# Six handoffs between the stages of a token stream: the last weight tile is run token tile by token tile, in one block

## The chip, the cores and the metric

The kernel runs on 1 core of one Trainium2 chip. The metric is device time in microseconds (us): the median of several runs, lower is better. Engines: PE (TensorE), DVE (VectorE), ACT (ScalarE), POOL (GpSimd) and SP (SyncE, which issues the DMAs). Each works through its own list of instructions in order.

## What is computed

Two transformer-like networks follow each other on 256 tokens of 1024 features. The change touches only the end of the second network, the "token phase", where the stream `x` passes through five sublayers and their norms:

```
x = ffn_sublayer(x, ...)         # "x00"
x = adaln_out(x, short_conv_mixer(adaln_in(x, ...)), ...)
x = ffn_sublayer(x, ...)         # "x01"
x = ffn_sublayer(x, ...)         # "x10"
x = adaln_out(x, window_attention(adaln_in(x, ...)), ...)
x = ffn_sublayer(x, ...)         # "x11"

def rmsnorm(x, g):  return x * rsqrt(mean(x * x) + RMS_EPS) * g
def adaln_in(x, g, shift, scale):       return rmsnorm(x, g) * (1 + scale) + shift
def adaln_out(x, y, g, gate, weight):   return x + weight * gate * rmsnorm(y, g)
```

Each sublayer thus ends with a norm of its output `y`, a gated add to `x`, and the norm of the new `x`, before the first matrix product of the next one can begin.

## The kernel before

Tokens lie in two tiles of 128 (`TT` = 2; token tile 0 and 1). `x_tok` and `y_tok` hold tokens on the partitions; products of a next stage need features on the partitions, so `token_norm` turns the normed `x` with PE and then modulates it (ACT) and splits it into a rounded and a rest part (DVE: `hT_hi`, `hT_lo`).

Every product is three passes (rounded and rest parts of weights and data). Weights stream by DMA into `raw`, 2 MB tiles in four quarters. ACT rounds a quarter (`split_hi`, line 330), DVE makes the rest (`split_lo`, line 343), and each quarter has one buffer in `w_hi` and `w_lo`: a quarter of the next tile can be rounded only when PE has told that it used the same quarter of the tile before (`section_done`, the signal `used`). `split_ahead` puts this rounding of the next tile into the lists of ACT and DVE; at the last tile of a group the next tile is the first of the next stage, of which ACT rounds three quarters (`HI_EARLY` = 3) and DVE splits two (`LO_EARLY` = 2) at that place of their lists, and the rest in `token_norm`.

A feed-forward sublayer is `token_gate_up` (11 tiles) and `token_down` (6 tiles; the last has 4 rows of 128 where others have 8). The conv and attention sublayers end with `token_out` (2 tiles of 8 rows). In both, each quarter of a tile is multiplied for token tile 0 and then token tile 1, and then signalled as used. When the last tile is done, ACT squares and sums both halves of `y` out of PSUM (`keep_squares`, line 2874), DVE multiplies them by the gate row (`keep_gated`, line 2862), and the two take turns on the banks by semaphores.

Each sublayer is a block of its own (`nc.Block`); a block ends with a barrier over the engines. The next block begins with `token_norm`: DVE sums the squares of both token tiles (line 2844), ACT takes the root (2833) and rounds the fourth quarter of the weights, DVE makes the reciprocal (2849) and adds both token tiles to `x_tok` (2851); ACT squares each (2760) and takes its root (2762), DVE normalises (2789, 2792), PE turns (2737), ACT modulates (2769), DVE splits (2799, 2800), PE begins. In between PE broadcasts the next gate row (1051). `finish` does the sum, root and add for the last sublayer and stores `x`.

There are thus five handoffs from a stage to the next, and the end: x00 to conv, conv to x01, x01 to x10, x10 to attention, attention to x11, x11 to the store. The first, third and fourth follow a down projection, the second and fifth an output projection.

Of the kernel before, what the change touches and what calls it, by code (L numbers as in the profile page):

```python
# [30 lines left out]
P = 128  # L31
# [139 lines left out]
class WeightStream:  # L171
# [57 lines left out]
    def whole_before(self, g):  # L229
        return sum(o.n for o in self.groups if not o.split and o.first < g.first)  # L230

# [176 lines left out]
def _build(nc, ctx, a, out):  # L408
# [386 lines left out]
    def project_down(pe, t, x_parts, unit):  # L795


        for start, n, parts in weights.sections(pe, t, t % 2, t // 2):
            for m in range(TT):
                for c in range(n):  # L800
                    group, row = divmod(8 * t + start + c, FC)
                    mm = product(pe, ps[:, unit + group, m * 512:(m + 1) * 512],
                                 [x[:, row, m * P:(m + 1) * P] for x in x_parts],
                                 [w_[:, c, :] for w_ in parts], False, row == 0, row == FC - 1)
            weights.section_done(mm)

# [1913 lines left out]
    def token_norm(parts_y, scale, shift, gain, full, gate):  # L2720
# [5 lines left out]
        def register(block):  # L2726
            split_first = weights.first_tile(weights.group()) if parts_y else None

            @block.tensor
            def _(pe):  # L2730
# [9 lines left out]
                pe.wait_ge(x_normed.sem, x_normed.at(1))  # L2740
                for c in range(KC):
# [9 lines left out]
            def _(act):  # L2751
                if parts_y:
                    root_of_sums(act)
                weights.split_hi(act, split_first, range(HI_EARLY, QUARTERS))
                s_ = Steps(act, act_step)
                for t in range(TT):
                    if parts_y:

                        act.wait_ge(x_added.sem, x_added.at(t + 1))
# [3 lines left out]
                                   bias=eps[:], scale=1.0 / D).then_inc(x_rooted.sem, 1)  # L2763

# [12 lines left out]
            def _(dve):  # L2777
                v = Steps(dve, vec_step)
                if parts_y:
                    sum_squares(dve, parts_y)  # L2780
                gate_columns(dve, *gate)
                dve.scalar_tensor_tensor(out=scol[:], in0=scale, scalar=1.0, in1=gain,
                                         op0=ALU.add, op1=ALU.mult).then_inc(cols_ready.sem, 1)
                if parts_y:
                    add_scaled(dve, v)
                for t in range(TT):

                    dve.wait_ge(x_rooted.sem, x_rooted.at(t + 1))
                    v.link(dve.reciprocal(stat[:, 12 + t:13 + t], stat[:, 10 + t:11 + t]))
                    for part in range(1 + t):  # L2790
# [4 lines left out]
                           .then_inc(x_normed.sem, 1)  # L2795
                for pair in range(KC // 2):
# [8 lines left out]
            if parts_y:  # L2805
                sums_done()
# [22 lines left out]

    def root_of_sums(act):  # L2830

        act.wait_ge(y_summed.sem, y_summed.at(1))
        act.activation(stat[:, 2:4], stat[:, 0:2], ACT.Sqrt, bias=eps[:], scale=1.0 / D) \  # L2833
           .then_inc(y_rooted.sem, 1)

    def sums_done():
        y_summed.base += 1
        y_rooted.base += 1
        x_added.base += TT

    def sum_squares(dve, parts_y):

        sums = stat[:, 32:40].rearrange("p (t g) -> p t g", g=4)[:, :, 0:parts_y]
        dve.tensor_reduce(stat[:, 0:2], sums, AX_X, ALU.add).then_inc(y_summed.sem, 1)  # L2844

    def add_scaled(dve, v):

        dve.wait_ge(y_rooted.sem, y_rooted.at(1))
        v.link(dve.reciprocal(stat[:, 4:6], stat[:, 2:4]))  # L2849
        for t in range(TT):  # L2850
            dve.scalar_tensor_tensor(out=x_tok[:, t, :], in0=y_tok[:, t, :],  # L2851
                                     scalar=stat[:, 4 + t:5 + t], in1=x_tok[:, t, :],
                                     op0=ALU.mult, op1=ALU.add).then_inc(x_added.sem, 1)
# [72 lines left out]
    def token_down(block, name, hff):  # L2926
# [14 lines left out]
        def _(pe):  # L2941
            for t in range(DOWN_TILES):
# [3 lines left out]
                project_down(pe, t, parts, 2)  # L2946
# [19 lines left out]
        y_squared.base += 2 * TT  # L2966
        y_gated.base += 2 * TT
        weights.end()

# [44 lines left out]
    def token_out(block, name, h, ready=None):  # L3014

        weights.begin(name)

# [5 lines left out]
        def _(pe):  # L3023
            for t in range(2):
                project_tokens(pe, t, tiles_of(2 + t), h, arrive=None if t else ready)

        @block.scalar
        def _(act):
            load_root_table(act)
            for t in range(2):  # L3030
                split_ahead(act=act, tile=(t, t, 0), quarters=range(HI_EARLY if t else QUARTERS))
                product_wait(act, t)
                keep_squares(act, 2 + t, t, 512)

        @block.vector
        def _(dve):
            for t in range(2):
                split_ahead(dve=dve, tile=(t, t, 0), quarters=range(LO_EARLY if t else QUARTERS))
                product_wait(dve, t)
                keep_gated(dve, 2 + t, t, 512)  # L3040
        y_squared.base += 2 * TT
        y_gated.base += 2 * TT
        weights.end()

# [37 lines left out]
    def finish(parts_y):  # L3082

        with nc.Block(no_gpsimd_drain=True) as block:  # L3084
            @block.scalar
            def _(act):
                root_of_sums(act)

            @block.vector
            def _(dve):  # L3090
                sum_squares(dve, parts_y)
                add_scaled(dve, Steps(dve, vec_step))

            @block.sync
            def _(sp):
                for t in range(TT):

                    sp.wait_ge(x_added.sem, x_added.at(t + 1))
                    sp.dma_start(out[0, t * P:(t + 1) * P, :], x_tok[:, t, :]) \
                      .then_inc(stored.sem, 16)  # L3100
                sp.wait_ge(stored.sem, 16 * TT)
        sums_done()
# [12 lines left out]
    def enter(parts_y, l, k, gain, weight):  # L3115

        (full,) = carve((KC, SEQ))
        return token_norm(parts_y, mod_cols(l, k + 1, 0), lambda c: modcol[:, l, k * KC + c, 0:1],
# [3 lines left out]
    def ffn(name, parts_y, l, k, gain):  # L3122
# [6 lines left out]
        with nc.Block(no_gpsimd_drain=True) as block:  # L3129
            entry = entered if parts_y is None else enter(parts_y, l, k, gain, 0.5)  # L3130
            token_gate_up(block, name, hff, silu, prod, entry)
            token_down(block, name, hff)
        return 2
# [207 lines left out]
    def conv(before):  # L3341
# [3 lines left out]
        with nc.Block(no_gpsimd_drain=True) as block:  # L3345
            ready = token_conv(block, b_gate, u, up, y, yT, enter(before, 0, 3, 2, 1.0))
            token_out(block, "convout_x", yT, ready)
        return 2
# [81 lines left out]
    def queries_and_keys(block, qk, rot, vx, qkT, cos, sin, tmp, band, sink, entry):  # L3430
# [25 lines left out]
        def _(sp):  # L3456
            sp.dma_start(cos, a["k_cos"]).then_inc(loaded.sem, 16)
# [263 lines left out]
    for l in range(DEPTH):  # L3721
# [69 lines left out]

    left = ffn("x00", None, 0, 0, 0)
    left = conv(left)
    left = ffn("x01", left, 0, 6, 4)
    left = ffn("x10", left, 1, 0, 0)
    begin_stretch("attention", 14592, 0)
    entry = enter(left, 1, 3, 2, 1.0)
    scores, qk, rot, vx, qkT, cos, sin, tmp, band, sink, less_sink, pT = carve(
        (2, 2, 512), (TT, 24, HD), (TT, 24, HD), (TT, 256), (12, SEQ), (TT, 2, 16), (TT, 2, 16),
        (8 * 32,), (TT, P), (NQ,), (NQ,), (2, 2, 4, P))  # L3800
    with nc.Block(no_gpsimd_drain=True) as block:
        rotate_late = queries_and_keys(block, qk, rot, vx, qkT, cos, sin, tmp, band, sink, entry)
# [83 lines left out]
```

## Time and profile before

| | |
|---|---|
| median of 3 runs | 3528.63 us (3527.3 to 3529.12) |
| the profiled execution, its own time | 3527.4 us |
| its span, first to last instruction | 3525.6 us |
| mean granted clock of TensorE | 0.914 of full speed |
| PE busy over the span | 2891.5 us (82%) |
| DVE, ACT, POOL busy | 2344.4 us (66%), 1049.6 us (30%), 964.9 us (27%) |

The token phase fills roughly the last three tenths of the span. Busy time of PE counts broadcasts and turns too, and a matmul is as busy at half the clock as at full.

### The profile page before, as it was taken

How to read it: one execution, taken by the hardware profiler on the slowest of the kernel's cores; microseconds unless marked ns; L12 is line 12 of the kernel's file. 1: busy time of each engine (PE TensorE's matmuls, PEld its weight loads, DVE VectorE, ACT ScalarE, POOL GpSimd, SP SyncE). 2: the span in 40 equal slices, each digit the busy share in tenths (PEclk: the TensorE clock that was granted, in tenths of full speed). 3: DMA queues.
4: the chain of work that ended last, by engine and by line, in shares of the span. 5: the costliest groups of instructions: out<-in, count | busy, mean ns of one | idle time of the engine just before them, and what ended most of it. 6: DMA issues, size and time to landing. Idle time of an engine off the chain costs nothing. (4 is left out here: it accounts for less than half of the span.)

```text
span 3525.6 us, 42284 instructions
## 1 busy us (share of the span) xinstructions
PE 2891.5 (82%) x15924; PEld 2234.5 (63%) x15924; DVE 2344.4 (66%) x3769; ACT 1049.6 (30%) x1550; POOL 964.9 (27%) x1028
## 2 busy tenths in 40 slices
PE   7898679946499678898599625777899999999999
PEld 6687368445286228596287212222798898997897
DVE  4657966688777766657966886565555655557654
ACT  3544110010110114443200101111444554546653
POOL 0000054564544560000344567777000000000000
PEclk9999789978799899999699857999999999999999
DMA  7754999999999994746999999999454455553253
GB/s 280 290 206 173 422 396 423 422 403 383 357 410 421 370 401 157 273 156 255 406 410 422 388 399 405 418 403 419 148 186 157 154 183 175 169 177 122 84 181 129
DMA packets 225456, 1034.14 MB, mean 293 GB/s; under 512 B 29256, under 2 KB 32408, under 8 KB 167192
## 3 DMA queue, kind: packets, MB, share of 16 engines
q0 software_dynamic: 147456, 536.94, 38.2%
q1 hardware_dynamic: 77848, 495.17, 37.9%
q8 instruction: 97, 1.59, 0.2%
q14 instruction: 55, 0.45, 0.0%
HBM read 1030.96 MB, written 1.05 MB: 293 GB/s over the span
## 5 line engine op out<-in xcount | busy, mean ns | idle before, releaser
L343 DVE TENSOR_TENSOR w_lo<-raw,w_hi 128x1024 fp32r<-128x1024 f32 (+1 forms) x460 | 551.7, 1205 | 504.9 <-ACT w_hi L330 503.8
L2152 POOL DMA_INDIRECT arena_layer<-in_peer_u,arena_layer x512 | 481.4, 940 | 1222.1 <-DVE arena_layer L2062 757.5
L2218 DVE CUSTOM_DVE_ANT_0 arena_layer<-arena_layer,ps 128x1024 f32<-128x1024 f32 x512 | 606.0, 1218 | 150.5 <-DMA arena_layer<-in_peer_u,arena_layer 126.1
L330 ACT ACTIVATE w_hi<-raw 128x1024 fp32r<-128x1024 f32 (+1 forms) x460 | 479.0, 1044 | 654.9 <-PE ps L772 652.2
L772 PE MATMUL ps<-hT_hi,w_hi 128*128 128x256 f32 x2240 | 642.6, 287 | 22.2 <-DVE hT_lo L2800 6.1
L772 PE MATMUL ps<-hT_lo,w_hi 128*128 128x256 f32 x2240 | 640.3, 286 | 0.0
L772 PE MATMUL ps<-hT_hi,w_lo 128*128 128x256 f32 x2240 | 640.0, 286 | 0.0
L2214 DVE SCALAR_TENSOR_TENSOR ps<-arena_layer,ps 128x1024 f32<-128x1024 f32 x344 | 443.2, 1288 | 234.4 <-DMA arena_layer<-in_peer_v,arena_layer 221.7
L2152 POOL DMA_INDIRECT arena_layer<-in_peer_v,arena_layer x512 | 483.2, 944 | 279.1 <-DVE ps L2214 148.8
L772 PEld LDWEIGHTS ps<-hT_hi,w_hi 128*128 128x128 f32 x2240 | 437.0, 195 | 25.1 <-issue 25.1
L772 PEld LDWEIGHTS ps<-hT_lo,w_hi 128*128 128x128 f32 x2240 | 437.0, 195 | 0.0
L772 PEld LDWEIGHTS ps<-hT_hi,w_lo 128*128 128x128 f32 x2240 | 436.6, 195 | 0.0
L2252 PE MATMUL ps<-arena_layer,parts_context 128*128 128x512 f32 x672 | 329.9, 616 | 94.9 <-DMA arena_layer<-in_peer_v,arena_layer 91.6
L2252 PEld LDWEIGHTS ps<-arena_layer,parts_context 128*128 128x128 f32 x672 | 115.8, 191 | 305.7 <-issue 263.6
L772 PE MATMUL ps<-parts_context,w_whole 128*128 128x256 f32 x1216 | 271.4, 386 | 45.2 <-PEq L998 45.2
L772 PE MATMUL ps<-parts_context,raw 128*128 128x256 f32 x1280 | 279.8, 381 | 12.0 <-PEq L998 12.0
L772 PEld LDWEIGHTS ps<-parts_context,w_whole 128*128 128x128 f32 x1216 | 235.7, 194 | 79.3 <-issue 46.1
L772 PEld LDWEIGHTS ps<-parts_context,raw 128*128 128x128 f32 x1280 | 244.3, 191 | 45.8 <-issue 12.4
L772 PE MATMUL ps<-w_hi,parts_ffn_x 128*128 128x512 f32 x704 | 220.5, 394 | 0.0
L772 PEld LDWEIGHTS ps<-w_hi,parts_ffn_x 128*128 128x128 f32 x704 | 132.4, 188 | 30.5
L772 PE MATMUL ps<-w_whole,parts_context 128*128 128x512 f32 (+1 forms) x352 | 146.5, 576 | 0.0
L772 PE MATMUL ps<-w_lo,parts_ffn_x 128*128 128x512 f32 x352 | 138.9, 395 | 0.0
(398 smaller groups left out, 3155.4 us busy)
## 6 DMA issues: line engine op xcount, KB each, us to landing
raw<-in_ffn_w_gu SPq DMA_DIRECT2D x122, 1024.0 KB
raw<-in_ffn_w_down SPq DMA_DIRECT2D x54, 1024.0 KB
raw<-in_w_ada SPq DMA_DIRECT2D x48, 1024.0 KB
raw<-in_w_in SPq DMA_DIRECT2D x44, 1024.0 KB
raw<-in_w_mod SPq DMA_DIRECT2D x40, 1024.0 KB
w_whole<-in_w_mod SPq DMA_DIRECT2D x32, 1024.0 KB
w_whole<-in_ffn_w_gu SPq DMA_DIRECT2D x32, 1024.0 KB
raw<-in_conv_w_in SPq DMA_DIRECT2D x18, 1024.0 KB
```

Of the source, the lines that this page charges most:

```text
L330: act.activation(self.hi[:, k, 0:g.chunks(t)[k] * g.cols], self.part(g, t, slot, k // 2, g.starts(t, k), g.starts(t, k + 1)), ACT.Copy).th ...
L343: dve.tensor_tensor(self.lo[:, k, 0:n], self.part(g, t, slot, k // 2, g.starts(t, k), g.starts(t, k + 1)), self.hi[:, k, 0:n].bitcast(F32) ...
L772: mm = pe.matmul(out_, stay, move, start=start and n == 0, stop=stop and n == len(combos) - 1, skip_group_check=True)
L2152: gp.indirect_dma_start(self.grow[:, slot % GR, :], None, self.tables[slot // half_way], bass.IndirectOffsetOnAxis(ap=self.index[:, k:k + ...
L2214: dve.scalar_tensor_tensor(out=self.tile, in0=row, scalar=cell, in1=self.tile, op0=ALU.mult, op1=ALU.add) \
L2218: dve.tensor_tensor_reduce(row, row, self.tile, 1.0, 0.0, ALU.mult, ALU.add, cell).then_inc(row_used.sem, 1)
L2252: mm = pe.matmul(ps[:, t, cols], self.diagonals[:, side, r, :], self.grow[:, k % GR, cols], start=opens and r == 0, stop=True, skip_group_ ...
```

## The change

All stages of the token phase go into one block, without barriers between them. The last tile of each down and output projection is multiplied for token tile 0 over all four quarters and then for token tile 1 (`project_down_by_token`, `project_by_token`); a quarter is signalled as used only in the second round. A new class `Tail` holds what follows: squares, sum, root, gate, reciprocal and add, each for one token tile. `token_norm` calls it in the lists of ACT and DVE; after an output projection (`early`) token tile 0 is also squared and normalised before token tile 1's work. ACT rounds the fourth quarter of the next weights after the squares of the new `x`, where it did so before them. PE also waits for the gating before it turns, and SP waits for the first normed tile before it loads the tables of the attention stage, since buffers are now shared without a barrier.

```diff
+    def project_down_by_token(pe, t, x_parts, unit, first):
+        for m in range(TT):
+            for start, n, parts in weights.sections(pe, t, t % 2, t // 2):
+                for c in range(n):
...
+                if m == TT - 1:
+                    weights.section_done(mm)
+            if m == 0:
+                mm.then_inc(first.sem, 1)
...
+    class Tail:
+        def __init__(self, g, width, early, both_done):
+            self.g, self.width, self.early = g, width, early
+            first, self.both_done = first_summed.at(1), both_done
+            self.first_done = lambda eng: eng.wait_ge(first_summed.sem, first)
+        def square(self, act, t):
+            (self.both_done if t else self.first_done)(act)
...
+            act.activation(rows[:, 1 + t, 0:self.width], self.place(t), ACT.Square,
+                           accum_out=stat[:, 32 + 4 * t + self.g:33 + 4 * t + self.g]) \
+               .then_inc(y_squared.sem, 1)
+        def root(self, act, t):
+            act.wait_ge(y_summed.sem, y_summed.at(t + 1))
+            act.activation(stat[:, 2 + t:3 + t], stat[:, t:t + 1], ACT.Sqrt, bias=eps[:],
+                           scale=1.0 / D).then_inc(y_rooted.sem, 1)
+        def sum_and_gate(self, dve, t):
+            at, cols = 32 + 4 * t, slice(self.g * self.width, (self.g + 1) * self.width)
+            dve.wait_ge(y_squared.sem, y_squared.at(t + 1))
+            dve.tensor_tensor(stat[:, t:t + 1], stat[:, at:at + 1], stat[:, at + 1:at + 2],
+                              ALU.add).then_inc(y_summed.sem, 1)
+            dve.tensor_tensor(y_tok[:, t, cols], self.place(t), rows[:, 0, cols],
+                              ALU.mult).then_inc(y_gated.sem, 1)
+        def add(self, dve, v, t):
+            dve.wait_ge(y_rooted.sem, y_rooted.at(t + 1))
+            v.link(dve.reciprocal(stat[:, 4 + t:5 + t], stat[:, 2 + t:3 + t]))
+            dve.wait_ge(y_gated.sem, y_gated.at(t + 1))
+            dve.scalar_tensor_tensor(out=x_tok[:, t, :], in0=y_tok[:, t, :],
+                                     scalar=stat[:, 4 + t:5 + t], in1=x_tok[:, t, :],
+                                     op0=ALU.mult, op1=ALU.add).then_inc(x_added.sem, 1)
...
                 pe.wait_ge(x_normed.sem, x_normed.at(1))
+                pe.wait_ge(y_gated.sem, y_gated.at(TT))
...
+                tail.square(act, 0)
+                tail.root(act, 0)
+                if tail.early:
+                    square_x(0)
+                tail.square(act, 1)
+                tail.root(act, 1)
+                if not tail.early:
+                    square_x(0)
+                square_x(1)
+                weights.split_hi(act, split_first, range(HI_EARLY, QUARTERS))
...
+                tail.sum_and_gate(dve, 0)
+                tail.add(dve, v, 0)
+                if tail.early:
+                    normalise(0)
+                tail.sum_and_gate(dve, 1)
+                tail.add(dve, v, 1)
+                if not tail.early:
+                    normalise(0)
+                normalise(1)
...
-        finished = {FC // 8: 0, DOWN_TILES - 1: 1}
+        finished = {FC // 8: 0}
...
+        tail = Tail(1, width, False, weights.product_waiter(last))
...
-                project_down(pe, t, parts, 2)
+                if t == last:
+                    project_down_by_token(pe, t, parts, 2, first_summed)
+                else:
+                    project_down(pe, t, parts, 2)
...
+        tail = Tail(1, 512, True, weights.product_waiter(1))
...
+            project_tokens(pe, 0, tiles_of(2), h, arrive=ready)
+            project_by_token(pe, 1, tiles_of(3), h, first_summed)
...
             for t in range(2):
                 split_ahead(act=act, tile=(t, t, 0), quarters=range(HI_EARLY if t else QUARTERS))
-                product_wait(act, t)
-                keep_squares(act, 2 + t, t, 512)
+                if t == 0:
+                    product_wait(act, t)
+                    keep_squares(act, 2, 0, 512)
...
+    def finish(block, tail):
+        @block.scalar
+        def _(act):
+            for t in range(TT):
+                tail.square(act, t)
+                tail.root(act, t)
+        @block.vector
+        def _(dve):
+            v = Steps(dve, vec_step)
+            for t in range(TT):
+                tail.sum_and_gate(dve, t)
+                tail.add(dve, v, t)
...
+            sp.wait_ge(x_normed.sem, x_normed.at(1))
             sp.dma_start(cos, a["k_cos"]).then_inc(loaded.sem, 16)
...
     with nc.Block(no_gpsimd_drain=True) as block:
+        tail = ffn(block, "x00", None, 0, 0, 0)
+        tail = conv(block, tail)
+        tail = ffn(block, "x01", tail, 0, 6, 4)
+        tail = ffn(block, "x10", tail, 1, 0, 0)
...
+        tail = token_out(block, "attn_o", hT, ready)
+        finish(block, ffn(block, "x11", tail, 1, 6, 4))
```

## Rows read from the trace of the kernel before

**Rows 1.** Busy time by engine, last 1025.6 us; columns: stretch, length, each engine, granted clock.

```profile
2500.00:3525.60 1025.60, 986.08 (x6898) 907.41 (x6896) 594.43 (x748) 522.66 (x699) 0.00 (x0) 0.99 0.47 157
```

**Rows 2.** The same view, five handoffs, last product's end to the next stage's first product.

```profile
2681.50:2691.85 10.35, 4.74 (x32) 3.94 (x33) 7.56 (x16) 7.74 (x18) 0.00 (x0) 0.88 0.32 108
2787.67:2798.22 10.55, 5.07 (x32) 4.27 (x33) 7.56 (x16) 7.74 (x18) 0.00 (x0) 0.86 0.32 102
...
3188.37:3199.57 11.20, 6.71 (x32) 6.18 (x33) 7.56 (x16) 7.74 (x18) 0.00 (x0) 0.70 0.38 118
...
sum 52.79, PE 26.63 PEld 23.20 DVE 37.80 ACT 38.72 POOL 0.00; mean PE 5.33 PEld 4.64 DVE 7.56 ACT 7.74 POOL 0.00
```

**Rows 3.** Timeline of ACT, first handoff; columns: start us, us, instruction, what ended idle.

```profile
2677.39 1.06 ACT L330 ACTIVATE w_hi<-raw 128x1024 fp32r<-128x1024 f32 x1 [0.82 <-PE ps L772]
...
2680.19 1.06 ACT L330 ACTIVATE w_hi<-raw 128x1024 fp32r<-128x1024 f32 x1 [0.39 <-PE ps L772]
2681.50 0.60 ACT L2874 ACTIVATE rows<-ps 128x512 f32<-128x512 f32 x1 [0.26 <-PE ps L772]
2682.00 0.19 ACT L2874 ACTIVATION_READ_ACCUMULATOR rows<-ps 128x1 f32 x1
...
2683.50 0.29 ACT L2833 ACTIVATE stat<-stat,eps 128x2 f32<-128x2 f32 x1 [0.58 <-DVE stat L2844]
2683.70 1.04 ACT L330 ACTIVATE w_hi<-raw 128x1024 fp32r<-128x1024 f32 x1
...
2686.72 1.04 ACT L2760 ACTIVATE rows<-x_tok 128x1024 f32<-128x1024 f32 x1
...
2687.89 0.29 ACT L2762 ACTIVATE stat<-stat,eps 128x1 f32<-128x1 f32 x1
2689.50 1.02 ACT L2769 ACTIVATE arena_conv_x<-ps,modcol,scol 128x256 f32<-128x256 f32 x2 [1.32 <-PE ps L2737]
```

**Rows 4.** Timeline of DVE, the same handoff.

```profile
2676.60 0.69 DVE L343 TENSOR_TENSOR w_lo<-raw,w_hi 128x512 fp32r<-128x512 f32 x1 [2.04 <-ACT w_hi L330]
...
2681.51 1.41 DVE L2862 TENSOR_TENSOR y_tok<-ps,rows 128x512 f32<-128x512 f32 x2 [0.46 <-PE ps L772]
2683.30 0.16 DVE L2844 TENSOR_REDUCE stat<-stat 128x2 f32<-128x4 f32 x1 [0.39 <-PEq L3129]
...
2683.82 0.17 DVE L2849 RECIPROCAL stat<-stat 128x2 f32<-128x2 f32 x1 [0.21 <-ACT stat L2833]
2684.02 2.48 DVE L2851 SCALAR_TENSOR_TENSOR x_tok<-y_tok,stat,x_tok 128x1024 f32<-128x1024 f32 x2
...
2687.05 0.75 DVE L2792 TENSOR_SCALAR y_tok<-x_tok,stat 128x1024 f32<-128x1024 f32 x1
```

**Rows 5.** Timeline of PE, the same handoff: broadcast of the gate row, turns.

```profile
2683.59 2.05 PE L1051 MATMUL ps<-ident,bcol 128*128 128x128 f32 x16 [2.12 <-DVE bcol L2705]
2687.86 2.69 PE L2737 MATMUL ps<-ident,y_tok 128*128 128x128 f32 x16 [2.22 <-DVE y_tok L2792]
```

**Rows 6.** Timeline of ACT, output projection ahead of the second handoff.

```profile
2772.76 2.94 ACT L330 ACTIVATE w_hi<-raw 128x1024 fp32r<-128x1024 f32 x3
...
2784.98 1.06 ACT L330 ACTIVATE w_hi<-raw 128x1024 fp32r<-128x1024 f32 x1 [1.75 <-PE ps L772]
```

**Rows 7.** Timeline of ACT and of DVE at the end.

```profile
3517.40 0.60 ACT L2874 ACTIVATE rows<-ps 128x512 f32<-128x512 f32 x1 [4.93 <-PE ps L772]
...
3519.92 2.48 DVE L2851 SCALAR_TENSOR_TENSOR x_tok<-y_tok,stat,x_tok 128x1024 f32<-128x1024 f32 x2
```

**Rows 8.** Busy time and clock, first products after the first three handoffs (columns as Rows 1).

```profile
2691.85:2696.23 4.38, 4.38 (x20) 4.38 (x21) 4.28 (x8) 2.31 (x5) 0.00 (x0) 0.50 0.00 0
...
sum 11.61, PE 11.60 PEld 11.61 DVE 11.37 ACT 8.54 POOL 0.00; mean PE 3.87 PEld 3.87 DVE 3.79 ACT 2.85 POOL 0.00
```

**Rows 9.** Timeline of SP and DVE in the attention stage: weight loads after the tables', first use.

```profile
3191.92 13.35 SPq L270 DMA_DIRECT2D raw<-in_attn_w_qkv  x2
...
3213.52 0.42 DVE L3371 TENSOR_TENSOR arena_attention<-arena_attention 128x256 f32<-128x256 f32 x1 [0.47 <-ACT arena_attention L3493]
```

More of the change, by code:

```diff
@@ L2724, in token_norm @@
+    def token_norm(tail, scale, shift, gain, full, gate):
         normed = y_tok
         def register(block):
-            split_first = weights.first_tile(weights.group()) if parts_y else None
+            split_first = weights.first_tile(weights.group())
             @block.tensor
@@ L2778, in _, with normalise @@
                 v = Steps(dve, vec_step)
[L2779 to L2786, printed above, removed]
+                def normalise(t):
                     dve.wait_ge(x_rooted.sem, x_rooted.at(t + 1))
@@ L2795, in _ @@
                            .then_inc(x_normed.sem, 1)
+                gate_columns(dve, *gate)
+                dve.scalar_tensor_tensor(out=scol[:], in0=scale, scalar=1.0, in1=gain,
+                                         op0=ALU.add, op1=ALU.mult).then_inc(cols_ready.sem, 1)
+                tail.sum_and_gate(dve, 0)
[7 more added lines that the diff above has]
+                normalise(1)
                 for pair in range(KC // 2):
@@ L2828, in load_root_table @@
         act.activation(stat[:, 60:61], eps[:], ACT.Sqrt)
[L2830 to L2853, printed above, removed]
     def keep_gated(dve, u, g, width):
@@ L3080, in context_add, with _ @@
         act_ready.base += 1
[L3082 to L3102, printed above, removed]
+    def finish(block, tail):
[10 more added lines that the diff above has]
+                tail.add(dve, v, t)
+        @block.sync
+        def _(sp):
+            for t in range(TT):
+                sp.wait_ge(x_added.sem, x_added.at(t + 1))
+                sp.dma_start(out[0, t * P:(t + 1) * P, :], x_tok[:, t, :]) \
+                  .then_inc(stored.sem, 16)
+            sp.wait_ge(stored.sem, 16 * TT)
     def mod_cols(l, k, s):
@@ L3128, in ffn @@
         silu, prod = carve((2, 512), (2, 512))
[L3129 to L3133, printed above, removed]
+        entry = entered if tail is None else enter(tail, l, k, gain, 0.5)
+        token_gate_up(block, name, hff, silu, prod, entry)
+        return token_down(block, name, hff)
     def context_ffn(name, l, k, gain, experts, heads):
@@ L3339, in token_conv, with conv @@
         return ready
-    def conv(before):
+    def conv(block, tail):
         begin_stretch("conv_x", 8208, 2 * KC * SEQ)
@@ L3344, in conv @@
         yT = carve((KC, SEQ), (KC, SEQ), of=parts)
[L3345 to L3348, printed above, removed]
+        ready = token_conv(block, b_gate, u, up, y, yT, enter(tail, 0, 3, 2, 1.0))
+        return token_out(block, "convout_x", yT, ready)
     def context_conv(experts):
```

66 lines of the change are left out of this document (35 added, 31 removed).

## The prediction

> **What bounds the kernel now.** I read the views in this order: busy time of the token phase, the five handoffs, then the timelines of ACT, DVE and PE through one handoff. In the last 1025.6 us PE is busy for 986 us [rows 1], so inside a stage nothing on ACT, DVE or the DMA queues decides; they are busy 522 to 594 us and hide. What PE does not fill lies in the handoffs. From the end of a stage's last product (called T; I take the start of the first square, which PE releases) to the first product of the next stage take 52.79 us in all five, 10.55 us or less in four, 11.20 in the fourth [rows 2]; PE's busy time there is only broadcast and turns. Inside, DVE works 7.56 and ACT 7.74 us: a chain that goes to and fro between them.
>
> In the first handoff the reader should follow that chain in [rows 3, 4]. T is 2681.50. ACT squares a half in 0.50 us and reads the sum 0.19 us later, twice; DVE gates both halves in 1.41 us. Then comes the block's end: the sum at 2683.30 waits 0.39 us for a sequencer, not for data. Sum to root is 0.20 us, root to reciprocal 0.32, reciprocal to add 0.20, two adds 2.48 (one 1.28, the second begins 1.20 after the first). The square of the second token tile begins at 2686.72, T + 5.22; from there on (square and its root 1.17 apart, normalise, turn, modulate at 2689.50, split, first product) the order is unchanged, so what the change does to the chain is read at this one point. ACT's list matters: the three roundings of the next weights stand ahead of the squares, at 2677.39, one between, and 2680.19, each released by PE [rows 3].
>
> **The change, part by part.** All times are relative to T.
>
> Down projections (handoffs 1, 3, 4). The three roundings and the square at T are 1.37 us apart on average ((2681.50 - 2677.39) / 3), so the last tile takes 5.48 us. Run by token tile, tile 0 is summed at -2.74. But a quarter counts as used only in the second round: at -2.06, -1.37, -0.69 and 0, where the first three were -4.11, -2.77 and -1.31. The roundings are still in ACT's list ahead of the new square of token tile 0. Back to back they come 0.94 apart ((2.94 - 1.06) / 2, [rows 6]): -2.06, -1.12, -0.18, and ACT is free at +0.76. The square thus starts after T, not at -2.74.
> - Square of tile 0: 0.76, its sum readable 1.45. DVE's sum 1.49, root 1.69, done 2.01. DVE gates in between from 1.56, and the next instruction can follow 0.60 later: reciprocal 2.16, add 2.36, done 3.64.
> - Square of tile 1: right after the root, 1.89 to 2.58. DVE's sum stands behind the add: 3.56, gate 3.63, root 3.76 to 4.08, reciprocal 4.23, add 4.43, done 5.71.
> - ACT squares the new tile 0 from 3.96, its root at 5.14 (done 5.43), and tile 1 at 5.75. DVE's normalise of tile 0 (5.83 to 6.58) is done before it is needed.
> So 5.75 instead of 5.22: +0.53 us each, although the barrier has gone. Gates and squares, which ran side by side, now stand one after the other.
>
> Output projections (handoffs 2, 5). Quarters are twice as long: the last rounding came at 2784.98, 2.69 before that handoff's square at 2787.67 [rows 2, 6]. By token tile, the third is released at about -1.37, so ACT is free at -0.42; tile 0 was summed at -5.5, so most of that time is lost to the queue. Same steps: sum 0.31, root 0.51, reciprocal 0.98, add 1.18 to 2.46. Here tile 0 goes on: square of new `x` 2.50, root 3.68, normalise 4.21. Only then comes tile 1 in both lists: square 3.88, sum 4.88 (behind the normalise on DVE), gate 4.95, root 5.08, reciprocal 5.55, add 5.75 to 7.03, square of new tile 1 at 7.07. So +1.85 us each.
>
> The end. No next weights are rounded after x11, so ACT is free, and tile 0 is added by +0.13. Square of tile 1 at 0, sum 0.73, root 0.93, reciprocal 1.40, add 1.60 to 2.88. Before, the second add ended at 3519.92 + 2.48 = 3522.40, T + 5.00 with T = 3517.40 [rows 7]. Gain 2.12 us; the store follows as before.
>
> Edits at no cost, with their cover. The fourth rounding moves behind the squares: 1.04 us in ACT's 1.32 us of idle time before the modulations [rows 3]; with that gone up to 1.04 per handoff would show. The last tile needs its fourth quarter 2.06 us into the tile (2675.99 + 2.06 = 2678.05); it is split by 2677.29 [rows 4], 0.76 to spare. PE's extra wait for the second gate ends at 4.6 after down projections, before tile 0 is normalised, and at 5.64 after output projections, where the second normalise is far later. SP's wait for the first normed tile puts four table loads, and behind them the weight loads that began at 3191.92, some 5 us later; the tables are first used at 3213.52 [rows 9], 21.6 us after the start of those loads. Fewer barriers on other engines gain nothing beyond the 0.39 already counted.
>
> Chain in sum: 3 x 0.53 + 2 x 1.85 - 2.12 = +3.2 us.
>
> The clock. After the first three handoffs the first products run at 0.50 granted clock, 1.2 instead of 2.4 GHz, for 4.38 us and 11.61 us in all [rows 8]: half of it, 5.8 us, is lost, 2.19 in the first handoff. The fourth shows it as 0.85 us of slow turns, the second 0.20 more [rows 2]. Together 6.85 us, 1.37 per handoff; the fifth paid nothing. Before that fall PE had stood still for 2.12 us ahead of the broadcast and 2.22 behind it [rows 5]. Now gate columns are made before the sums, so the broadcast comes earlier (+1.5 after a down, about 0 after an output projection), and the turn no earlier: pauses of 3.0 us, or of 3.6 and 2.6 us. What this costs no row of before shows. Bounds: nothing at any handoff (-6.85), or 2.19 + 0.85 = 3.04 at all five (+8.35). I take the price of the first handoff at all five, since its pauses are nearest to the new ones: 10.95, or 4.1 more than now. The Trainium skill (TensorE: Matmul & The Clock Gate, section "What's actually happening") has the low clock as the default that activity lifts, which speaks against a change that lengthens pauses; by that rule every handoff starts slow and the sum is the forecast, by the rows' own mean of 1.37 it would be 3531.8. Mean clocks of 0.88, 0.86 and 0.70 [rows 2] agree with it in part.
>
> Total: +3.2 + 4.1 = +7.3 us on the profiled execution's own 3527.4 (span 3525.6), so 3534.7. That execution is 1.2 below the median of the runs, to which the same difference gives 3528.63 + 7.3, 3536.
>
> **Rivals.**
> - The clock costs what it does now, because falls go on coming at some handoffs and not at others: only the chain counts, +3.2, 3531.8. For it: two of five handoffs pay nothing in their first products now. Against it: the longer pauses.
> - Token tile 0 really runs beneath tile 1's products (the other side). Place: ACT's list at the roundings. If they did not stand in front, the square of the last `x` tile would come at 2.92 after every handoff, 2.30 sooner than now: 5 x 2.30 + 2.12 = 13.6 us gained, 3515. It decides from where tile 0's square starts: the chain is even with before at +0.23 after down and at -2.27 after output projections (0.76 - 0.53, -0.42 - 1.85). Against it: ACT works in list order in every row, and the third release is fixed by PE.
> - The change does nothing that can be seen, handoffs 10.4 to 11.2 as now and only the end's 2.12 gained: 3526.5. It would need the queue to cost 0.5 to 1.9 less than I count.
>
> **How the numbers follow.** About 0.2% (7.06 us, 3521.6 to 3535.7) is what a measurement here can tell. Longer chain and dearer clock: 0.58, its own range 3533 to 3541 (the upper end is 3.2 + 8.35 on the median, rounded up), of which 0.50 slower and 0.08 same, below 3535.7. Clock as now: 0.26, same. Nothing to be seen: 0.08, same. Tile 0 beneath: 0.08, faster. The likeliest gives 3536. The range for 8 in 10 reaches down to the clock as now with some luck in it, 3528, and up to 3541. Slower 0.50, same 0.42, faster 0.08.
>
> **What would show it.** In the profile after: three roundings directly ahead of the first square on ACT, that square at about T + 0.8 after down and T - 0.4 after output projections; squares of the second new tile at T + 5.75 and T + 7.1; handoffs of about 10.9 and 12.2 us or more, with half clock in or before the first products of nearly all; the end 2.1 us shorter. I am wrong if a square of token tile 0 starts right after its 2.74 or 5.5 us, if handoffs after output projections are under 11.5, or if PE waits for weights in the second round.

## The result, and the profile after

The changed kernel takes 3542.1 us (median of 6 runs) where the kernel before takes 3528.88 beside it; ratio 1.0031, interval 1.0021 to 1.0041. In a second series it took 3537.55 (11 runs) against 3529.34; ratio 1.0018, 1.0009 to 1.0027. So it is slower, by 6 to 11 us by these ratios; the medians themselves lie 13.2 and 8.2 us apart. One run of 6050.65 us among those of the old order of products below, and one of 3738.72 among those of before beside it, are left out of the ratios.

The profiled execution of after took 3541.49 us, span 3539.7, mean granted clock 0.911. From the end of the first sublayer's last product (T of the first handoff) to the end of the span it is 3539.7 - 2687.50 = 852.2 us, before 3525.6 - 2681.50 = 844.1 [rows 2]: 8.1 us more, and this is what the change touches. The other 6 us of the profile lie ahead of T: 4.9 of them ahead of the token phase, in code that is the same in both kernels. Runs of this one kernel lie 9 us apart in the second series (3532.8 to 3541.8), and I take those 6 us for that scatter. Some 3 of them are clock: ahead of T after spent 580.3 us at half clock, before 573.4, and the other profiles below lie between 563 and 584.

The five handoffs in the busy-time view of after (columns: stretch, length, busy time of PE, its weight loads, DVE, ACT and POOL, granted clock, DMA share, GB/s); they answer to [rows 2]:

```profile
2687.50:2699.06 11.56, 5.73 (x32) 5.16 (x33) 8.84 (x20) 8.77 (x21) 0.00 (x0) 0.76 0.28 94
2794.97:2807.50 12.53, 5.69 (x33) 4.76 (x32) 7.37 (x16) 7.70 (x19) 0.00 (x0) 0.67 0.26 84
2998.15:3009.72 11.57, 5.73 (x34) 5.17 (x33) 8.85 (x20) 8.78 (x21) 0.00 (x0) 0.76 0.29 97
3200.01:3210.98 10.97, 4.24 (x32) 3.60 (x33) 8.85 (x20) 8.78 (x21) 0.00 (x0) 1.00 0.18 41
3330.17:3342.72 12.55, 5.74 (x32) 4.80 (x32) 7.36 (x16) 7.72 (x19) 0.00 (x0) 0.70 0.26 84
sum 59.18, PE 27.12 PEld 23.50 DVE 41.28 ACT 41.74 POOL 0.00; mean PE 5.42 PEld 4.70 DVE 8.26 ACT 8.35 POOL 0.00
```

59.18 us instead of 52.79. From here on T is the end of the last product itself. For before, T of [rows 2] is the start of the first square, 0.04 us later, so on the same T its handoffs take 53.0 us and its second new square comes at T + 5.26. The fourth had the full clock (1.00) all the way: 10.97 us is the length that the order of the work sets after a down projection. The first and third are 0.6 longer by turns at half clock.

The stretches at half clock that follow, same view and columns, against [rows 8]:

```profile
2699.06:2703.68 4.62, 4.62 (x21) 4.62 (x22) 4.52 (x8) 2.31 (x5) 0.00 (x0) 0.50 0.00 0
2807.50:2812.90 5.40, 5.40 (x25) 5.40 (x26) 5.21 (x8) 3.58 (x6) 0.00 (x0) 0.50 0.01 3
3009.72:3014.30 4.58, 4.58 (x21) 4.58 (x22) 4.48 (x8) 3.58 (x6) 0.00 (x0) 0.50 0.00 0
3210.98:3215.00 4.02, 4.02 (x18) 3.31 (x19) 3.92 (x7) 3.22 (x6) 0.00 (x0) 1.00 0.54 214
3342.72:3348.80 6.08, 6.08 (x28) 6.08 (x29) 5.21 (x8) 4.17 (x7) 0.00 (x0) 0.50 0.00 0
```

Four handoffs are followed by 4.62 + 5.40 + 4.58 + 6.08 = 20.68 us at 0.50, of which half, 10.3 us, is lost; before it was 11.61 and 5.8. The fourth paid nothing.

ACT's timeline of after, first and second handoff (T = 2687.50 and 2794.97), against [rows 3, 6]:

```profile
2685.51 2.95 ACT L335 ACTIVATE w_hi<-raw 128x1024 fp32r<-128x1024 f32 x3 [2.91 <-PE ps L777]
2688.37 0.57 ACT L2755 ACTIVATE rows<-ps 128x512 f32<-128x512 f32 x1
...
2689.46 0.58 ACT L2755 ACTIVATE rows<-ps 128x512 f32<-128x512 f32 x1
...
2693.34 1.06 ACT L2823 ACTIVATE rows<-x_tok 128x1024 f32<-128x1024 f32 x1 [0.34 <-DVE x_tok L2776]
...
2694.72 1.04 ACT L335 ACTIVATE w_hi<-raw 128x1024 fp32r<-128x1024 f32 x1
2696.71 1.47 ACT L2843 ACTIVATE arena_conv_x<-ps,modcol,scol 128x256 f32<-128x256 f32 x3 [0.95 <-PE ps L2802]
...
2793.68 1.06 ACT L335 ACTIVATE w_hi<-raw 128x1024 fp32r<-128x1024 f32 x1 [0.37 <-PE ps L777]
2794.65 0.58 ACT L2755 ACTIVATE rows<-ps 128x512 f32<-128x512 f32 x1
...
2797.55 1.06 ACT L2823 ACTIVATE rows<-x_tok 128x1024 f32<-128x1024 f32 x1 [1.71 <-DVE x_tok L2776]
...
2798.93 0.58 ACT L2755 ACTIVATE rows<-ps 128x512 f32<-128x512 f32 x1
...
2802.11 1.06 ACT L2823 ACTIVATE rows<-x_tok 128x1024 f32<-128x1024 f32 x1 [1.71 <-DVE x_tok L2776]
```

After the down projection three roundings (L335) stand back to back and tile 0's square (L2755) comes directly behind them, at T + 0.87, with no idle time in front: it waits for its place in the list. The second new square (the later L2823) is at T + 5.84. After the output projection the order is tile 0's square, tile 0's new square, and only then tile 1's square (2798.93, although its product was done at 2794.97); the second new square is at T + 7.14.

PE's timeline of after, broadcast and turns of the same two handoffs, against [rows 5]:

```profile
2689.10 2.05 PE L1070 MATMUL ps<-ident,bcol 128*128 128x128 f32 x16 [1.60 <-DVE bcol L2724]
2694.22 3.67 PE L2802 MATMUL ps<-ident,y_tok 128*128 128x128 f32 x16 [3.07 <-DVE y_tok L2859]
...
2794.80 1.95 PE L1070 MATMUL ps<-ident,bcol 128*128 128x128 f32 x16
2800.82 1.94 PE L2802 MATMUL ps<-ident,y_tok 128*128 128x128 f32 x8 [4.07 <-DVE y_tok L2769]
2804.36 1.97 PE L2802 MATMUL ps<-ident,y_tok 128*128 128x128 f32 x8 [1.60 <-DVE y_tok L2859]
```

The last column shows PE's pauses: 3.07 us behind the broadcast after a down projection, 4.07 and 1.60 after an output projection. In the latter, 1.94 us for eight turns shows the clock already down; at the fourth handoff, at full clock, eight turns take 1.09 us.

The end, ACT and DVE of after, against [rows 7]:

```profile
3533.70 0.60 ACT L2755 ACTIVATE rows<-ps 128x512 f32<-128x512 f32 x1 [1.56 <-PE ps L777]
...
3535.29 1.28 DVE L2776 SCALAR_TENSOR_TENSOR x_tok<-y_tok,stat,x_tok 128x1024 f32<-128x1024 f32 x1
```

The second add ends at 3536.57, 2.87 us after PE releases the square; before it was 5.00.

### The profile page after: what moved, and what is told of

It reads as the page before. It is cut to its first block and busy times, and to the rows that moved or that the text cites. A ratio compares the mean times of both kernels' runs of the same rounds, so it can differ in the third digit from the quotient of the medians.

```text
span 3539.7 us, 42235 instructions
## 1 busy us (share of the span) xinstructions
PE 2897.2 (82%) x15924; PEld 2233.8 (63%) x15924; DVE 2344.4 (66%) x3781; ACT 1049.8 (30%) x1556; POOL 965.5 (27%) x1028
## 3 DMA queue, kind: packets, MB, share of 16 engines
HBM read 1030.96 MB, written 1.05 MB: 292 GB/s over the span
## 5 line engine op out<-in xcount | busy, mean ns | idle before, releaser
L335 ACT ACTIVATE w_hi<-raw 128x1024 fp32r<-128x1024 f32 (+1 forms) x460 | 478.2, 1043 | 667.4 <-PE ps L777 664.4
L777 PE MATMUL ps<-hT_hi,w_hi 128*128 128x256 f32 x2240 | 644.5, 288 | 19.8 <-PEq L2366 5.9
```

What stands on the lines that cost most here:

```text
L335: act.activation(self.hi[:, k, 0:g.chunks(t)[k] * g.cols], self.part(g, t, slot, k // 2, g.starts(t, k), g.starts(t, k + 1)), ACT.Copy).th ...
L777: mm = pe.matmul(out_, stay, move, start=start and n == 0, stop=stop and n == len(combos) - 1, skip_group_check=True)
```

## The experiments

T is in each the end of a stage's last product. "Second new square" is ACT's square of token tile 1 of the new `x`. "Lost" is half of the time at 0.50 granted clock in the 12 us behind the start of a next stage's first product, summed over the five handoffs, in the profiled execution, one profile of each kernel. Ratios are to runs of the kernel before in the same series: 3528.88 us beside the first row of after; 3530.2 us beside tile 0 not carried on first, the old order, squares ahead and after with pauses filled; 3529.34 us beside the other four.

| kernel | median us | ratio, interval | five handoffs us | lost us |
|---|---|---|---|---|
| before | 3528.88 | | 53.0 | 5.8 |
| after | 3542.1 | 1.0031 (1.0021 to 1.0041) | 59.2 | 10.3 |
| after, again | 3537.55 | 1.0018 (1.0009 to 1.0027) | 58.8 | 7.9 |
| token tile 0 not carried on first | 3530.97 | 1.0004 (0.9995 to 1.0013) | 53.9 | 5.6 |
| old order of products | 3537.75 | 1.0023 (1.0014 to 1.0032) | 57.9 | 6.0 |
| neither: block and serial halves alone | 3532.28 | 1.0008 (0.9999 to 1.0017) | 53.8 | 8.6 |
| squares ahead of the roundings | 3520.85 | 0.9976 (0.9967 to 0.9985) | 41.1 | 8.4 |
| after, pauses filled | 3533.0 | 1.0012 (1.0003 to 1.0021) | 60.9 | 0 |
| before, pauses filled | 3527.28 | 0.9992 (0.9983 to 1.0001) | 53.9 | 0 |
| squares ahead, pauses filled | 3511.42 | 0.9950 (0.9937 to 0.9963) | 40.4 | 0 |

Half is somewhat too much. The same stage, from its first product to the next T, in after and in after with pauses filled (columns as above):

```profile
2807.50:2998.15 190.65, 190.65 (x1320) 178.70 (x1320) 101.96 (x108) 91.19 (x99) 0.00 (x0) 0.99 0.52 176
2798.66:2986.95 188.29, 188.29 (x1323) 176.35 (x1321) 101.70 (x108) 91.00 (x98) 0.00 (x0) 1.00 0.53 178
```

This stage lost 2.36 us, where half of its 5.40 us at 0.50 is 2.70. The five stages behind the handoffs together take 777.9 us in each of the three kernels with filled pauses, 782.9 in before, 787.0 and 784.9 in the two profiles of after. By these lengths before lost 5.0 us to the clock and after 9.1 and 7.0. With them the account from T of the first handoff to the end closes: handoffs +6.2, stages +4.1, the end (last product to last instruction) -2.2, together +8.1 us for after; +5.9, +2.0 and -2.2, together +5.7, for its second profile.

**Token tile 0 not carried on first after output projections.**

```diff
-        tail = Tail(1, 512, True, weights.product_waiter(1))
+        tail = Tail(1, 512, False, weights.product_waiter(1))
```

> The changed kernel, but after output projections token tile 0 is no longer squared and normalised ahead of token tile 1's sum, gate and add. Theory 'chain': in handoffs 2 and 5 the square of the second new tile moves from T + 7.1 to T + 4.6, handoffs from 12.5 to about 10 us, 5 us less than the changed kernel in all (ratio to before about 1.0017). Rival 'pauses': the clock is the larger cost and PE pauses as long; handoffs shorten but half clock stays in all of them, under 3 us gained. Rival 'elsewhere': the time was lost ahead of the token phase, nothing changes (1.003).

Handoffs 2 and 5 in the busy-time view of this kernel:

```profile
2787.08:2797.13 10.05, 4.86 (x33) 4.06 (x32) 7.28 (x16) 7.61 (x19) 0.00 (x0) 0.83 0.34 107
...
3320.13:3330.19 10.06, 5.16 (x34) 4.45 (x32) 7.28 (x16) 7.62 (x19) 0.00 (x0) 0.83 0.30 105
```

The second new square of the second handoff (T = 2787.08):

```profile
2791.74 1.06 ACT L2823 ACTIVATE rows<-x_tok 128x1024 f32<-128x1024 f32 x1 [0.34 <-DVE x_tok L2776]
```

12.5 became 10.05: 5 us for one word, as the chain has it, and the second new square moved from T + 7.14 to T + 4.66. The kernel as a whole gained more than those 5 us in its profile because the clock also cost 4.7 us less. The next runs speak against this part being the edit's doing: with tile 0 carried on first the clock cost 6.0 in one of them, without it 8.6 in another. Beside the second series of after the ratio fell from 1.0018 to 1.0004, 4.9 us.

**Old order of products in the last tiles; the block, the serial halves and the early tile 0 stay.**

```diff
-            first, self.both_done = first_summed.at(1), both_done
-            self.first_done = lambda eng: eng.wait_ge(first_summed.sem, first)
+            self.first_done = self.both_done = both_done
...
-                if t == last:
-                    project_down_by_token(pe, t, parts, 2, first_summed)
-                else:
-                    project_down(pe, t, parts, 2)
+                project_down(pe, t, parts, 2)
...
-            project_by_token(pe, 1, tiles_of(3), h, first_summed)
+            project_tokens(pe, 1, tiles_of(3), h)
```

> The changed kernel with the last tiles multiplied in the old order (each quarter for both token tiles, then signalled as used); Tail, its order and the one block stay. Theory 'chain': ACT is free of the roundings at T, so down handoffs lose the wait (second new square at T + 5.0, 0.8 earlier, three times), output handoffs keep their long chain (T + 7.5, 0.4 later, twice), and the end loses its 2.1: together about even with the changed kernel (1.003). Rival 'order of the products': if the new product order is what costs, back to before (1.000).

Handoffs after down projections took 10.59, 10.76 and 10.76 us, those after output projections 12.90 both. The second new square came at T + 5.03 after the first down projection, 0.81 sooner than with the new order, and at T + 7.52 in the second handoff, 0.38 later than with it; these two squares (T = 2689.35 and 2793.79):

```profile
2694.38 1.06 ACT L2821 ACTIVATE rows<-x_tok 128x1024 f32<-128x1024 f32 x1 [0.34 <-DVE x_tok L2775]
...
2801.31 1.06 ACT L2821 ACTIVATE rows<-x_tok 128x1024 f32<-128x1024 f32 x1 [1.71 <-DVE x_tok L2775]
```

So multiplying by token tile costs where the roundings come close together and gives little where they don't; the big price after output projections is another part's.

**The block and the serial halves alone** (the edit before this one, and the one word of the first).

> One block and the serial squares, sums, roots and adds alone: old order of products in all last tiles, and after output projections token tile 0 is not carried on first. With the barrier gone and the halves one after the other the second new square should come at T + 5.0 in all five handoffs (5.22 before), handoffs 10.6 to 10.8 as after down projections in the run with the old order; the end as before. So 1 us more or less than before plus what the clock does by chance (0 to 10 us, 5.8 before): ratio 1.000. Rival: the barrier's going is worth nothing and the serial chain costs 0.5 per handoff, 1.001; or the loss of 10 us belongs to the one block itself and stays, 1.003.

All five handoffs took 10.74 to 10.77 us, and the second new square of the second handoff was at 2793.74, T + 5.02: ACT's timeline of this kernel, tile 0's square and the two new squares:

```profile
2788.75 0.60 ACT L2754 ACTIVATE rows<-ps 128x512 f32<-128x512 f32 x1 [1.63 <-PE ps L777]
...
2791.94 1.04 ACT L2821 ACTIVATE rows<-x_tok 128x1024 f32<-128x1024 f32 x1
...
2793.74 1.06 ACT L2821 ACTIVATE rows<-x_tok 128x1024 f32<-128x1024 f32 x1 [0.34 <-DVE x_tok L2775]
```

What the block gains and what the serial halves cost nearly cancel (5.26 before, 5.02 now); no run has one without the other. With the two runs above and after this makes a square of four: carrying tile 0 on first costs 7.14 - 4.66 = 2.48 us with the new order and 7.52 - 5.02 = 2.50 with the old. The parts add up: block and serial halves 5 x -0.24, the order of products 3 x 0.81 after down and 2 x -0.37 after output projections, tile 0 first 2 x 2.49, the end -2.13, together +3.3 us; squares and end of after itself give +3.4. The clock cost 8.6 us here, with neither of the changed orders.

**Squares ahead of the roundings.** The three roundings and two splits of the next weights move from in front of tile 0's square into gaps behind it.

```diff
-                            quarters=range(HI_EARLY if t == last else QUARTERS))
+                            quarters=range(0 if t == last else QUARTERS))
...
                 tail.square(act, 0)
                 tail.root(act, 0)
+                weights.split_hi(act, split_first, (0,))
                 if tail.early:
                     square_x(0)
+                    weights.split_hi(act, split_first, (1,))
                 tail.square(act, 1)
...
                 square_x(1)
-                weights.split_hi(act, split_first, range(HI_EARLY, QUARTERS))
+                done = 2 if tail.early else 1
+                weights.split_hi(act, split_first, (done,))
...
                     ins.then_inc(pair_modulated.sem, 1)
+                weights.split_hi(act, split_first, range(done + 1, QUARTERS))
...
                 if tail.early:
+                    weights.split_lo(dve, split_first, (0,))
                     normalise(0)
...
+                if not tail.early:
+                    weights.split_lo(dve, split_first, (0,))
...
-                weights.split_lo(dve, split_first, range(LO_EARLY, QUARTERS))
+                    if pair:
+                        weights.split_lo(dve, split_first, (pair,))
...
```

> The changed kernel with the three early roundings (ACT) and two splits (DVE) of the next weights taken from ahead of token tile 0's square and put into the gaps of the chain behind it. Theory 'queue': token tile 0's work then runs beneath token tile 1's products, the second new square comes at about T + 2.9 in all five handoffs, handoffs about 8.1 us, 13 us less than before (0.996). Rival 'pauses': handoffs shrink, but half clock follows each and takes up to 3 us back each: 0.998 to 1.000. Rival 'elsewhere': 1.003.

ACT's timeline of this kernel, first handoff (T = 2684.21), and its handoffs in sum:

```profile
2681.48 0.60 ACT L2755 ACTIVATE rows<-ps 128x512 f32<-128x512 f32 x1 [2.16 <-PE ps L777]
...
2682.59 1.04 ACT L335 ACTIVATE w_hi<-raw 128x1024 fp32r<-128x1024 f32 x1
2684.25 0.60 ACT L2755 ACTIVATE rows<-ps 128x512 f32<-128x512 f32 x1 [0.61 <-PE ps L777]
...
2687.17 1.06 ACT L2823 ACTIVATE rows<-x_tok 128x1024 f32<-128x1024 f32 x1 [0.34 <-DVE x_tok L2776]
```

```profile
sum 41.12, PE 22.39 PEld 18.74 DVE 28.47 ACT 32.64 POOL 0.00; mean PE 4.48 PEld 3.75 DVE 5.69 ACT 6.53 POOL 0.00
```

Tile 0's square now begins at T - 2.73, released by PE, and the rest of its chain runs under tile 1's products. The second new square is at T + 2.96. Each handoff is 8.1 to 8.3 us, 18 less in sum than in after, and the kernel beats both. The moved roundings cost nothing that shows: PE's first products begin right behind DVE's split of the new `hT`, and with the pauses filled (below) the five stages are as long as in the other filled kernels. DVE's two splits moved together with ACT's three roundings, so how much of the 18 us either list would give alone is not shown. But the clock cost 8.4 us, more than before's 5.8.

**After, with PE's pauses filled.** Idle products of 128 columns, whose PSUM nobody reads, between PE's instructions in a handoff.

```diff
+                def fill(n):
+                    for _ in range(n):
+                        pe.matmul(ps[:, 0, 0:P], ident[:], ident[:], start=True, stop=True)
...
+                fill(20)
                 pe.wait_ge(x_normed.sem, x_normed.at(1))
                 pe.wait_ge(y_gated.sem, y_gated.at(TT))
                 for c in range(KC):
                     turn(0, c)
+                if tail.early:
+                    fill(12)
...
                     mm.then_inc(pair_turned.sem, 1)
+                fill(10)
```

> The changed kernel with idle matmuls on PE in the pauses of each handoff: 20 of 128 columns behind the broadcast, 12 between the turns after output projections, 10 behind the turns; they write a part of PSUM that nobody reads. Theory 'clock': half clock goes from the first products (10 us lost there in the changed kernel's trace), handoffs keep their 11.6 and 12.5 us: 7 to 10 us less than the changed kernel (1.0005 to 1.001). Rival 'chain alone': the falls of the clock come anyway or the fillers delay the turns: no gain (1.003 or more).

The first handoff in the busy-time view of this kernel:

```profile
2680.29:2692.14 11.85, 10.25 (x93) 10.25 (x93) 9.04 (x20) 8.97 (x21) 0.00 (x0) 1.00 0.28 91
```

The granted clock was 1.00 in all five handoffs and in all first products; nothing was lost. The handoffs grew by 1.7 us in sum, to 11.85 after down projections, where the order of the work alone sets 10.97, and 12.7 after output projections: the filling delays the turns. From T of the first handoff to the end this profile is 7.3 us shorter than after's. Ratio 1.0012 against 1.0031 and 1.0018 of after: the clock's part is of the size of several us, but an interval of 0.1% on either side does not fix it.

**Squares ahead, with pauses filled.** The same filling, sized to the shorter gaps: 8 behind the broadcast after down projections, 10 between the turns after output projections, 7 behind the last turn.

> The squares-first version plus idle products of 128 columns on PE, whose PSUM nobody reads: 8 behind the broadcast after down projections, 10 between the turns of the two token tiles after output projections, 7 behind the last turns. If the two costs (ACT's queue, the clock) add up, the handoffs stay at 8.1 to 8.3 us and the 8.4 us lost to half clock there goes: 3520.9 - 8.4 = 3512.5, ratio 0.995. Rival: in the shorter handoffs the idle products stand in front of turns and take back a part, handoffs 8.6 or more, 3515 or more. Second rival: the shorter pauses are not what lowers the clock there, and it stays at 3520, 0.9975.

First and second handoff in the busy-time view of this kernel, and the first products behind the first:

```profile
2682.25:2690.33 8.08, 7.32 (x62) 6.73 (x62) 6.53 (x14) 7.06 (x16) 0.00 (x0) 1.00 0.01 3
2784.19:2792.27 8.08, 7.61 (x66) 7.22 (x66) 4.42 (x10) 5.72 (x13) 0.00 (x0) 1.00 0.00 1
...
2690.33:2694.33 4.00, 4.00 (x33) 4.00 (x34) 3.93 (x6) 4.00 (x7) 0.00 (x0) 1.00 0.25 51
```

All handoffs 8.08 or 8.09, full clock throughout. Beside the version without filling the ratio goes from 0.9976 to 0.9950, 9.2 us, in two series; between the two profiles, from T of the first handoff to the end, it is 8.4 us, 7.7 by the lengths of the stages and 0.7 by the handoffs. From T of the first handoff to the end it is 3506.6 - 2682.25 = 824.35 us: 19.8 less than before, where the handoffs (12.5), the stages (5.0) and the end (2.2) sum to 19.7. This is the fastest version.

**Before, with pauses filled**: 9 such products behind the broadcast, 5 behind the turns.

> The kernel before with the same idle products: 9 behind the broadcast and 5 behind the turns, nothing else changed. If the clock is a cost of its own beside the order of the work, the handoffs keep 10.4 to 10.6 us, the half clock in first products goes, with the 0.85 of slow turns: 5.8 to 6.9 us less, ratio 0.998. Rival: the pause of 2.12 us ahead of the broadcast, which stays, is enough for falls as now, ratio 1.000.

PE's timeline of this kernel, first handoff (T = 2684.25):

```profile
2686.37 3.39 PE L1051 MATMUL ps<-ident,bcol 128*128 128x128 f32 x16 [2.12 <-DVE bcol L2705]
2689.55 2.51 PE L2737 MATMUL ps<-ident 128*128 128x128 f32 x18
2691.89 1.91 PE L2741 MATMUL ps<-ident,y_tok 128*128 128x128 f32 x16
```

Neither expectation holds whole. The first products lost nothing. But in the first two handoffs the clock fell inside the broadcast, behind the pause of 2.12 us. The pause, the broadcast's start and what follows, in the busy-time view of the first handoff:

```profile
2684.25:2686.37 2.12, 0.00 (x1) 0.01 (x1) 1.67 (x5) 1.47 (x5) 0.00 (x0) 1.00 0.03 12
2686.37:2686.82 0.45, 0.45 (x4) 0.45 (x5) 0.20 (x3) 0.45 (x2) 0.00 (x0) 1.00 0.00 0
2686.82:2689.55 2.73, 2.73 (x16) 2.73 (x14) 2.46 (x2) 2.09 (x5) 0.00 (x0) 0.50 0.88 279
```

The broadcast took 3.39 us instead of 2.05, the filling ran slowly, and the turns came at T + 7.64 instead of 6.4: 11.35 us for these handoffs, 10.38 for the other three. What the clock gave, two handoffs took back in part; the ratio, 0.9992, is not told apart from 1. Filling behind the broadcast came too late for these two falls; the pause ahead of it, where the block's end stands, was not filled in any run.

**After once more, unchanged.**

> The changed kernel once more, unchanged, for how firm its difference is. If the difference is made in the token phase alone, by chain and clock, 8 us, ratio 1.0023 here; if the 5 us that its first profile shows ahead of the token phase belong to it too, 13 us, 1.0037.

Handoffs 1, 3 and 4 in its busy-time view:

```profile
2690.25:2701.23 10.98, 4.24 (x33) 3.60 (x33) 8.85 (x20) 8.78 (x21) 0.00 (x0) 1.00 0.29 98
...
2999.98:3011.54 11.56, 5.38 (x32) 4.98 (x33) 8.85 (x20) 8.77 (x21) 0.00 (x0) 0.85 0.29 94
3199.83:3211.05 11.22, 5.11 (x33) 4.32 (x33) 8.85 (x20) 8.78 (x21) 0.00 (x0) 0.84 0.20 47
```

The same instructions, other falls of the clock: lost were 1.7, 2.9, 0, 1.7 and 1.6 us, where the first profile has 2.3, 2.7, 2.3, 0 and 3.0. From T of the first handoff to the end it is 3540.0 - 2690.25 = 849.75, 5.7 more than before, and 7.9 - 5.8 = 2.1 of that is clock in the first products (2.0 by the lengths of the stages). The ratio of 1.0018 is 6.4 us, close to the token phase's own difference.

## Why the prediction was right

**The list decides, as forecast.** Each time of the chain came within 0.11 us in the first two handoffs, and the other three and the second profile agree with these to 0.03: tile 0's square at T + 0.87 (0.76 predicted) and T - 0.32 (-0.42), the second new square at T + 5.84 (5.75) and T + 7.14 (7.07), the end 2.13 shorter (2.12). The prediction's T is the start of a square that PE releases, 0.04 later; on that T the second new squares are at 5.80 and 7.10, and the sum, which was to be 3.2, is 3 x 0.58 + 2 x 1.88 - 2.13 = 3.4 us. That the roundings in front of the square are the cause is shown: with them moved, and nothing taken away, the square starts at T - 2.73, released by PE.

**The total.** From T of the first handoff to the end after is 8.1 us longer in its first profile and 5.7 in its second, where 7.3 was predicted. The median of 3542.1 lies 1.1 above the upper end of 3541 that the prediction gives, and the profiled execution, 3541.49, well above its 3534.7: the 6 us ahead of T come on top, which no term of the prediction covers. By the ratios, 1.0031 and 1.0018 of 3528.63, it is 3539.6 and 3535.0.

**What the prediction did not separate** are the parts of +1.85 after output projections. It is not the order of the products, which gives 0.4 there, but tile 0's new square and norm ahead of tile 1's: 2.5 us per handoff, in which tile 1's finished product waits while ACT and DVE wait for each other over tile 0.

**The clock's sum was right in the first profile (10.3 us lost, 10.95 predicted), its distribution was not.** The price of the first handoff "at all five" came as four falls of 2.3 to 3.0 and none at the fourth; and in the second profile of the same kernel as four falls, at the first, second, fourth and fifth, 7.9 us. That the first sum came so near is luck. The difference of +4.1 mixes two sums as well: 10.95 counts first products alone, the 6.85 taken from it also 1.05 us of slow turns. On first products alone it is 10.95 - 5.8 = +5.15; the two profiles have +4.5 and +2.1. And half of the time at 0.50, the prediction's price, is more than the lengths of the stages lost.

The step from longer pauses to a dearer clock is not shown: the block with neither new order lost 8.6, squares ahead of the roundings, where the broadcast at the first handoff follows the products without a pause and the pause behind it is 2.05 us (2.22 before), 8.4, the old order of products 6.0. That the loss is made in PE's pauses of the handoffs is shown by the three kernels that fill them, all at 0. The Trainium skill (TensorE: Matmul & The Clock Gate, section "What's actually happening") says that the number of slow products at a kernel's start varies from run to run of one kernel. At the handoffs the traces vary in the same way, with 2.3 and 0 us at the third handoff of the same kernel; a kernel's start itself no run here shows. So 5.6 to 10.3 us is what these profiles of unfilled versions show.

**The covers held.** The fourth rounding (2694.72 to 2695.76) ends 0.95 us ahead of the modulation, which waits for PE; PE's wait for the second gate releases the turn after output projections, at T + 5.85, and is followed by another 1.60 us of waiting for the second norm; the attention stage, with its later tables, takes 119.19 us from first to last product (3210.98 to 3330.17), 119.12 before. PE does not wait for weights inside the last tiles of the first two handoffs.

**The rivals.** That token tile 0 runs beneath tile 1's products was rejected for the right reason, and its price was right too: the last new square at 2.92 was predicted for a list without the roundings in front, and 2.96 was measured, 2.92 on the prediction's T; the handoffs and the end then gave 11.7 + 2.1 = 13.8 us (13.6 predicted), less 2.6 of clock. Nothing to be seen, 3526.5, did not come. The clock as now, 3531.8, is not as clearly out: in both profiles the clock cost more than before, but its reason, falls at some handoffs and not at others, is what both show, and the second interval begins at 1.0009, which is 3531.8.

**Left open**: whether any part of what the two profiles of after show ahead of the token phase belongs to the change; the second ratio does not need it. Why the clock falls at one handoff and not at another stays open too. The version that carries tile 0 on first was not tried without its wait on the second gate.

## What to carry to other kernels

Work that a change makes ready sooner gains nothing while earlier entries of an in-order list stand in front: look for what its engine does in that moment, and move what is not urgent behind it (here 18 us of handoffs, with the same instructions). Of two halves of a chain, the one that ends last must not queue behind the other's follow-up work. Price the clock of a handoff as a range, since two profiles of one kernel lost 7.0 and 9.1 us, and fill TensorE's pauses where the filling can begin before the fall and fits into the gaps.

## What was not expected of the hardware

Two profiled executions of the same program had their falls of the clock at different handoffs: 10.3 and 7.9 us of half-clock loss as counted above. A pause of 2.12 us ahead of the broadcast was followed by half clock in two of five handoffs with the same pause, and by full clock in three. And idle products, none of which computes anything, were followed by a granted clock of 1.00 throughout, worth 9 us of 3520 in the version with the shortest handoffs.
